# The decode half of a retention scan: a broadcast matmul with the decay on Pool, one-column output matmuls, and a new order in the first head

## The chip, the cores and the metric

One Trainium2 chip, all 8 cores, one program that every core runs on its own share of the data (no communication between cores). The metric is the device time of the slowest core in microseconds. Engine names are those of the profile: PE is TensorE's matmul side, PEld its weight loads, DVE VectorE, ACT ScalarE, POOL GpSimd, SP the engine that issues most DMAs.

## What is computed

One layer of a hybrid decoder for a prompt group (8 sequences of 2048 tokens, one for each core) and a sample group (128 single tokens, 16 for each core, each with its own retention state). Cut to what matters here:

```
xn = rms_norm(x);  q|k|v|g|... = xn @ w_in          # w_in 1024 x 10240
q, k = rotary(q), rotary(k) / 16                    # 4 heads, key 256, value 512
# prompt, chunks of 128 tokens, for every head:
o = (q k^T * intra_decay) v + (q S) * q_decay;  S = gamma^128 S + (k * k_decay)^T v
# sample, for each of 16 tokens b and every head:
S_b = gamma * S_b + k_b v_b^T;   o_b = q_b S_b      # S_b 256 x 512, read and written in fp32
branch_ret = (silu(g) * o * rsqrt(mean(o^2) + eps)) @ w_ret_o
# then gMLP branch, merge, w_o, SwiGLU (2816), a final rms_norm
```

Outputs are both y, the prompt's final states, the 16 x 4 new sample states and the gMLP v rows.

## The kernel before

Five hand-written instruction streams, one for each engine, are tied together by counting semaphores; `due` drops a wait that an earlier one on the same engine implies. Nothing is scheduled by a tool: the order on each engine is the order of the code.

The first third of the run is the retention scan. It has 64 steps, n = 0 to 63, step n being head h = n // 16 and chunk c = n % 16. A step of PE is, in order: the scores (L450) and two transposes of k (L456), the v projection of step n + 1 (`v_proj`, L314), the output of the chunk (L469, L474), the update for the prompt's state (L480, two matmuls into PSUM banks 4 and 5), in most steps half a pair of q/k projections for a later block (`qk_pair`, L307), in the first head one transposed tile of the normed input (`xn_t`, L285, which runs XAHEAD = 7 tiles ahead), the g projection of step n + 1 (`g_proj`, L314), and last the sample part. v and g share PSUM bank 2, so each waits until the other has been read out.

The sample part handles one of the core's 16 tokens in each step, token b = c. SP loads the state SD (512 KB) and stores the new one. POOL picks row c of k by a masked multiply (L1408), so that two small matmuls (L523, a pair in 16-row tiles) form the outer product k v^T in banks 4 and 5; DVE makes `SD = gamma * SD + PSUM` in one instruction over 1024 columns (`sample_state`, L1059), ACT casts it to bf16 (`sd_cast`, L782), and one step later two matmuls with 16-column weights (`sample_o`, L408, a pair in two column tiles) add that token's output row to bank 3. Once a head, the 16 rows are summed, squared, gated, transposed on PE (`gos_tr`, L395) and put in the tile GT.

The other engines' part of a step: DVE makes the masked scores (`scm`, L1109), `sample_state` of the last token, in the first head `x_norm` (L1028) of a tile, the state update S (L1143), the gate `go` (L1150), and where there is a q/k pair the rotary (L1044, L1045 read PSUM; L1051, L1052 read two SBUF tiles). ACT makes `kdt` (L830), `v_evac` (L745), a square with a sum for the output's rms (L848), `sd_cast`, in the first head `x_evac` (L738), then `g_evac` (L752), the bf16 copy of S (L874) and in the first head `x_square` (L732). POOL makes the rsqrt of the sum (`rstd`, L1385 and L1388), which `go` waits for; the k transposes of the next step wait for `go`, since both use bank 6. POOL also issues the weight loads (L1364).

A step without a q/k pair is called short below: c = 5, 8, 11 and 14 in heads 2 to 4, and a few at the end; in the first head c = 5, 8, 9 and 14.

## Time and profile before

| what | value |
|---|---|
| median of 3 runs | 1498.41 us (1498.12 to 1498.73) |
| the profiled execution's own time | 1498.54 us |
| its span on the slowest core (core 5) | 1497.0 us |
| spans of the 8 cores | 1493.1 to 1497.0 us |
| busy: PE, DVE, ACT, POOL | 97%, 47%, 35%, 14% |
| PE's share of the chain that ended last | 88% |

The scan takes the first 550 us or so, the rest is dense projections. Matmuls are pipelined and their ends are modelled: a row of eight matmuls lasts until its last one has drained, so the time that a piece of work takes on PE is read from its start to the start of the next row.

### The profile page before, as it was taken

The numbers are of one execution on the slowest core, as the hardware profiler recorded it, in microseconds if no ns is written. First come the engines' busy times: TensorE is split into PE (matmuls) and PEld (weight loads), VectorE is DVE, ScalarE is ACT, GpSimd is POOL, SyncE is SP. The second block draws the span as 40 slices with busy tenths as digits, with TensorE's granted clock in tenths as the row PEclk, the third lists the DMA queues.
The fourth block names the chain that finished last, engine by engine and source line by source line (L and its number), as shares of the span: only waits on it lengthen the run. The fifth ranks groups of instructions, "written<-read, shape, count | busy, mean of one in ns | idle before, by whom it ended". The sixth has DMA issues, their size and how long they took to land.

```text
span 1497.0 us, 23737 instructions; the slowest of 8 cores (1493.1 to 1497.0 us)
## 1 busy us (share of the span) xinstructions
PE 1456.5 (97%) x8140; PEld 740.6 (49%) x8140; DVE 706.0 (47%) x854; ACT 523.9 (35%) x921; POOL 215.9 (14%) x439
## 2 busy tenths in 40 slices
PE   6899999999999999999999999999999999999997
PEld 5344444444444445555555555455544555455543
DVE  2576667767666751111366744463233222322256
ACT  3666465465565461111444311253100111011122
POOL 1322122122222120000233200111000000000011
PEclk9999999999999999999999999999999999999999
DMA  9798579779968967050310443443252133030013
GB/s 195 178 253 210 178 179 219 177 192 211 228 177 190 223 188 128 1 85 1 59 29 1 82 62 57 85 141 57 33 82 37 20 57 49 9 56 1 1 73 155
DMA packets 132693, 163.07 MB, mean 109 GB/s; under 512 B 39200, under 2 KB 90784, under 8 KB 132576
## 3 DMA queue, kind: packets, MB, share of 16 engines
q1 hardware_dynamic: 85248, 114.89, 26.9%
q0 software_dynamic: 47328, 46.66, 22.1%
q8 instruction: 68, 1.11, 0.3%
q14 instruction: 49, 0.40, 0.1%
HBM read 155.63 MB, written 44.17 MB: 133 GB/s over the span
## 4 chain that ended last, share of the span: by engine, by line
PE 88%; DVE 4%; ACT 3%; issue 3%; POOL 1%; DMA 0%; DVEq 0%; ACTq 0%; SPq 0%; POOLq 0%
PE PS L314 12%; PE PS L713 11%; PE PS L698 10%; PE PS L702 10%; PE PS L386 7%; PE PS L307 7%; PE PS L654 4%; PE PS L617 4%; PE PS L608 4%; PE PS L374 4%; PE PS L561 3%; PE PS L575 3%; PE PS L480 2%; PE PS L474 1%; DVE MT L1044 1%
## 5 line engine op out<-in xcount | busy, mean ns | idle before, releaser
L314 PE MATMUL PS<-W,XT 128*128 128x512 bf16 (+1 forms) x1088 | 257.7, 380 | 1.4 <-ACT TM L752 1.0
L985 ACT ACTIVATE TM<-PS 128x384 f32<-128x384 f32 (+2 forms) x110 | 56.8, 516 | 346.1 <-PE PS L698 284.6
L1309 DVE TENSOR_TENSOR MT<-PS,TM 128x384 bf16<-128x384 f32 (+2 forms) x110 | 64.6, 587 | 239.0 <-PE PS L702 235.5
L698 PE MATMUL PS<-XT,W 128*128 128x384 bf16 (+2 forms) x880 | 171.5, 338 | 0.3 <-ACT XT L973 0.3
L702 PE MATMUL PS<-XT,W 128*128 128x384 bf16 (+2 forms) x880 | 171.5, 338 | 0.0
L713 PE MATMUL PS<-W,MT 128*128 128x512 bf16 (+1 forms) x748 | 162.3, 379 | 0.0
L314 PEld LDWEIGHTS PS<-W,XT 128*128 128x128 bf16 (+1 forms) x1088 | 99.8, 97 | 116.3 <-issue 9.2
L307 PE MATMUL PS<-XT,W 128*128 128x384 bf16 (+2 forms) x640 | 121.5, 344 | 3.5 <-DVE MT L1045 2.1
L702 PEld LDWEIGHTS PS<-XT,W 128*128 128x128 bf16 x880 | 86.1, 98 | 67.5
L698 PEld LDWEIGHTS PS<-XT,W 128*128 128x128 bf16 x880 | 85.9, 98 | 67.5 <-issue 0.7
L386 PE MATMUL PS<-GT,W 128*128 128x384 bf16 (+2 forms) x640 | 118.2, 338 | 0.0
L713 PEld LDWEIGHTS PS<-W,MT 128*128 128x128 bf16 (+1 forms) x748 | 72.3, 97 | 89.7 <-issue 2.6
L1385 POOL TENSOR_TENSOR stat<-stat,cstt 128x1 f32<-128x1 f32 (+1 forms) x119 | 23.9, 201 | 613.6 <-ACT TM L848 299.0
L1143 DVE SCALAR_TENSOR_TENSOR TM<-TM,PS 128x1024 f32<-128x1024 f32 x60 | 73.2, 1220 | 68.0 <-PE PS L480 68.0
L1318 DVE TENSOR_TENSOR GT<-PS,GT 128x1024 f32<-128x1024 f32 x48 | 58.8, 1225 | 75.7 <-PE PS L713 75.7
L307 PEld LDWEIGHTS PS<-XT,W 128*128 128x128 bf16 x640 | 63.4, 99 | 58.1 <-issue 7.7
L1095 DVE TENSOR_TENSOR MT<-PS,TM 128x384 bf16<-128x384 f32 (+2 forms) x40 | 23.5, 587 | 135.9 <-PE PS L386 135.1
L386 PEld LDWEIGHTS PS<-GT,W 128*128 128x128 bf16 x640 | 62.6, 98 | 49.2
L752 ACT ACTIVATE TM<-PS 128x512 bf16<-128x512 f32 x64 | 38.3, 598 | 137.4 <-PE PS L314 137.4
L1059 DVE SCALAR_TENSOR_TENSOR MT<-MT,PS 128x1024 f32<-128x1024 f32 x64 | 77.4, 1210 | 1.0 <-PE PS L523 1.0
L1388 POOL TENSOR_TENSOR stat<-stat,mhalf 128x1 f32<-128x1 f32 (+1 forms) x119 | 68.3, 574 | 17.3 <-POOL stat L1385 0.4
L794 ACT ACTIVATE TM<-PS 128x384 f32<-128x384 f32 (+2 forms) x40 | 20.6, 516 | 133.9 <-PE PS L374 131.7
(125 smaller groups left out, 1880.2 us busy)
## 6 DMA issues: line engine op xcount, KB each, us to landing
MT<-st_in SPq DMA_DIRECT2D x64, 512.0 KB, 5.5
rss<-MT SPq DMA_DIRECT2D x64, 512.0 KB, 4.1
W<-w_in POOLq DMA_DIRECT2D x16, 1024.0 KB, 13.7
W<-w_ffn_in POOLq DMA_DIRECT2D x10, 1024.0 KB, 13.7
GT<-xp SPq DMA_DIRECT2D x16, 512.0 KB, 9.4
TM<-xp SPq DMA_DIRECT2D x16, 512.0 KB, 3.5
yp<-TM SPq DMA_DIRECT2D x16, 512.0 KB, 2.7
TM<-cs SPq DMA_DIRECT2D x12, 384.0 KB, 4.9
```

The lines of the kernel that those rows point to most:

```text
L307: ins = eng.matmul(PS[:, u, 0:e - a], w[:, kc, kk * 256 + u * 128:kk * 256 + (u + 1) * 128], XT[:, kc, a:e], start=(kc == 0), stop=(kc == 7))
L314: ins = eng.matmul(PS[0:e - a, bank, :], XT[:, kc, a:e], w[:, kc, :], start=(kc == 0), stop=(kc == 7))
L374: ins = eng.matmul(PS[:, ba, 0:e - a], w[:, kc, fl * 128:(fl + 1) * 128], XT[:, kc, a:e], start=(kc == 0), stop=(kc == 7))
L386: ins = eng.matmul(PS[:, br, 0:e - a], w[:, kc, fl * 128:(fl + 1) * 128], GT[:, kh * 8 + kc, a:e], start=(kh == 0 and kc == 0), stop=(kh = ...
L608: ins = eng.matmul(PS[:, ba, 0:e - a], w[:, kc, fl * 128:(fl + 1) * 128], XT[:, kc, a:e], start=(kc == 0), stop=(kc == 7))
L698: ins = eng.matmul(PS[:, pr[0], 0:e - a], w[:, kc, (fl % 4) * 128:(fl % 4 + 1) * 128], XT[:, kc, a:e], start=(kc == 0), stop=(kc == 7))
L702: ins = eng.matmul(PS[:, pr[1], 0:e - a], w[:, kc, (fl % 4) * 128:(fl % 4 + 1) * 128], XT[:, kc, a:e], start=(kc == 0), stop=(kc == 7))
L713: ins = eng.matmul(PS[0:e - a, pr[j], :], MT[:, kc, a:e], w[:, kc, :], start=(kc == 0), stop=(kc == nk - 1))
L1059: STT(out=SD[n % 3], in0=SD[n % 3], scalar=GAM[n // NCH], in1=PS[:, 4:6, :], op0=ALU.mult, op1=ALU.add).then_inc(sst, 1)
L1143: STT(out=S, in0=S, scalar=CD[h], in1=PS[:, 4:6, :], op0=ALU.mult, op1=ALU.add).then_inc(s_up, 1)
L1309: TT(out=MT[:, un[2], a:e], in0=PS[:, pr[1], 0:e - a], in1=SL[gi % 3][:, 0:e - a], op=ALU.mult).then_inc(f_done, 1)
L1388: eng.tensor_tensor(out=st, in0=st, in1=mhalf[0:p, :], op=ALU.pow).then_inc(s_out, 1)
```

## The change

1. The sample increment. POOL's masked multiply and its tile `ksel` go. PE makes one matmul of 128 x 128 x 512 with `ident[:, c:c+1]` broadcast over 128 columns as weights and v of all 16 tokens (zeros in the other rows) as data: bank 4 then holds v_b in each of 128 partitions. DVE multiplies by k_b as a per-partition scalar and adds the state, in two instructions of 512 columns. The product gamma * SD is a new POOL instruction over 128 x 1024 fp32, `decay(n)`, which stands ahead of `rstd(n)` on POOL.
2. The sample output. `sample_o` has the state's 128 x 128 blocks as weights and one column of q as data: eight matmuls of one column in place of two of 512. DVE copies the four result columns (`sample_o_evac`). The output now lies transposed; `gos_tr` and its copy go, the sum of squares over partitions is made by four fp32 matmuls of 16 columns with broadcast weights once a head (`sample_ss`). The sample's g projection is 32 matmuls of 16 columns in place of 8 of 512 (`sample_g`), and the two transposes of k in `sample_v` go.
3. PSUM: g gets bank 3 for itself, so v no longer waits for g's read-out nor g for v's.
4. A fourth buffer SD, states loaded two steps ahead, not one; in the first head x is loaded two tiles earlier.
5. Order in the first head: `x_square` and `x_norm` run one tile further ahead; `x_square(c + 8)` stands behind `kdt` on ACT, `x_norm(c + 8)` behind `go` on DVE; at n = 11 the q/k pair and its rotary come before the v projection and before the update of S. At the start `x_square(7)` and `x_square(8)` come before the output square of step 0.
6. The two update matmuls (L480) are issued in the order (1, 0); only the second waits for `sample_state`.

The core of the diff:

```diff
@@ pe_program
-            if n == 1:
-                if due(v_ev, 1):
-                    eng.wait_ge(v_ev, 1)
-            else:
-                if due(g_ev, n):
-                    eng.wait_ge(g_ev, n)
+            if n == 2:
+                if due(g_ev, 1):
+                    eng.wait_ge(g_ev, 1)
+            if due(v_ev, n):
+                eng.wait_ge(v_ev, n)
...
-            token_proj(("g", n // NCH), 2, *tcol(n % NCH + 1), g_full)
+                if due(g_ev, n):
+                    eng.wait_ge(g_ev, n)
+            token_proj(("g", n // NCH), 2 if n == 0 else 3, *tcol(n % NCH + 1), g_full)
...
+        def sample_g(h):
+            w = wt(("g", h))
+            for f in range(4):
+                for kc in range(8):
+                    ins = eng.matmul(PS[:, 1, f * NS:(f + 1) * NS], w[:, kc, f * 128:(f + 1) * 128], XT[:, kc, 0:NS], start=(kc == 0), stop=(kc == 7))
+            ins.then_inc(gs_full, 1)
...
-            for hf in range(2):
-                ins = eng.matmul(PS[32 * hf:32 * hf + NS, 3, :], qsel[:, hf, b, :], SDb[n % 2][:, hf, :],
-                                 start=(b == 0), stop=(b == NCH - 1), tile_position=(0, 32 * hf))
+            if due(kq_ok, h + 1):
+                eng.wait_ge(kq_ok, h + 1)
+            if due(so_ev, n):
+                eng.wait_ge(so_ev, n)
+            if n < NCH and n + 1 + XAHEAD < NT:
+                if due(xt_ev, n + XAHEAD + 2):
+                    eng.wait_ge(xt_ev, n + XAHEAD + 2)
+            for j in range(4):
+                for hf in range(2):
+                    ins = eng.matmul(PS[:, 7, 256 + j:257 + j], SDb[n % 2][:, hf, j * 128:(j + 1) * 128], qsc[h % 2][:, hf, b:b + 1],
+                                     start=(hf == 0), stop=(hf == 1))
             ins.then_inc(so_full, 1)
+
+        def sample_ss(h):
...
+            for j in range(4):
+                ins = eng.matmul(PS[:, 7, 264:264 + NS], ones, sqs[:, j * NS:(j + 1) * NS], start=(j == 0), stop=(j == 3))
+            ins.then_inc(ss_full, 1)
...
+            if n == 11:
+                qk_pair(m + 1, qk_slot(n))
             if n + 1 < N:
                 v_proj(n + 1)
...
-            for hf in range(2):
-                r = 32 * hf
-                ins = eng.matmul(PS[:, 4 + hf, :], ksel[n % 2][r:r + NS, :], vbs[r:r + NS, :], start=True, stop=True, tile_position=(r, 0))
-            ins.then_inc(skv_full, 1)
+            eng.matmul(PS[:, 4, :], ident[:, c:c + 1].to_broadcast([128, 128]), vbs, start=True, stop=True).then_inc(svb_full, 1)
@@ act_program
         x_square(6)
+        x_square(7)
...
             eng.activation(out=kdt[n % 2], in_=bfbank(6)[:, 0:256], func=AF.Copy, scale=cst[:, 132 + h:133 + h]).then_inc(kd_ok, 1)
...
+            if h == 0 and c + XAHEAD + 1 < NT:
+                x_square(c + XAHEAD + 1)
             if n + 1 < N:
                 v_evac(n + 1)
@@ dve_program
-            STT(out=SD[n % 3], in0=SD[n % 3], scalar=GAM[n // NCH], in1=PS[:, 4:6, :], op0=ALU.mult, op1=ALU.add).then_inc(sst, 1)
+            if due(sdk, n + 1):
+                eng.wait_ge(sdk, n + 1)
+            if due(svb_full, n + 1):
+                eng.wait_ge(svb_full, n + 1)
+            for hf in range(2):
+                ins = STT(out=SD[n % NSD][:, hf, :], in0=PS[:, 4, :], scalar=ksc[h % 2][:, hf, b:b + 1], in1=SD[n % NSD][:, hf, :],
+                          op0=ALU.mult, op1=ALU.add)
+            ins.then_inc(sst, 1)
...
             STT(out=go[n % 2], in0=PS[:, 6, :], scalar=stat[:, 4 + n % 4:5 + n % 4], in1=sg[n % 3], op0=ALU.mult, op1=ALU.mult).then_inc(go_ok, 1)
-            if c == 1 and h > 0:
+            if h == 0 and c + XAHEAD + 1 < NT:
+                x_norm(c + XAHEAD + 1)
@@ pool_program
+        def decay(n):
+            if due(d_si[n % NSD], 16 * (n // NSD + 1)):
+                eng.wait_ge(d_si[n % NSD], 16 * (n // NSD + 1))
+            eng.tensor_scalar(out=SD[n % NSD], in0=SD[n % NSD], scalar1=GAM[n // NCH], scalar2=None, op0=ALU.mult).then_inc(sdk, 1)
...
-            eng.tensor_scalar(out=ksel[n % 2][0:48, :], in0=ksv[0:48, :], scalar1=eye[:, c:c + 1], scalar2=None, op0=ALU.mult).then_inc(ksel_ok, 1)
...
+            if n > 0:
+                decay(n)
+            if h == 0 and c + XAHEAD + 1 < NT:
+                i = c + XAHEAD + 1
                 rstd(i, trow(i), i % 4, eps0, x_sq, x_ve, x_rs)
...
             rstd(n, 128, 4 + n % 4, cst[:, 136 + h:137 + h], o_sq, o_ve, o_rs)
+            if n == 0:
+                decay(0)
@@ sp_program
+            if n == 0:
+                st_load(1)
+            if n + 2 < N:
+                st_load(n + 2)
```

How the instructions stand. The line numbers of the changed kernel differ from those of the one before.

PE, step 1 of the first head, before: scores and k transposes, v, output, state update, q/k pair, x tile, g, then the sample pair and the increment pair.

```order
L450 MATMUL PS<-MT 128x128 x2
L456 MATMUL PS<-identt,MT 128x128 x2
L314 MATMUL PS<-W,XT 128x512 x8
L469 MATMUL PS<-TM 128x512
L474 MATMUL PS<-TM,MT 128x512 x2
L480 MATMUL PS<-TM 128x512 x2
L307 MATMUL PS<-XT,W 128x384 x16
L285 MATMUL PS<-identt,GT 128x128 x8
L314 MATMUL PS<-W,XT 128x512 x8
L408 MATMUL PS<-MT,TM 16x512 x2
L523 MATMUL PS<-TM 128x512 x2
```

The same step in the changed kernel:

```order
L451 MATMUL PS<-MT 128x128 x2
L457 MATMUL PS<-identt,MT 128x128 x2
L311 MATMUL PS<-W,XT 128x512 x8
L472 MATMUL PS<-TM 128x512
L477 MATMUL PS<-TM,MT 128x512 x2
L487 MATMUL PS<-TM 128x512 x2
L304 MATMUL PS<-XT,W 128x384 x16
L284 MATMUL PS<-identt,GT 128x128 x8
L311 MATMUL PS<-W,XT 128x512 x8
L401 MATMUL PS<-TM,MT 128x1 x8
L528 MATMUL PS<-TM,identt 128x512
```

Only the last two rows differ: eight one-column matmuls and one of 512 stand where two and two of 512 stood.

ACT at the start of the scan, before: `x_square(6)`, the sample's v and k copies (L815 to L825), `kdt(0)`, `v_evac(1)`, `x_square(7)`, the output square, then four tiles of XT.

```order
L732 ACTIVATE GT,stat<-GT 128x1024
L815 CAST TM<-PS 16x512
L816 CAST TM<-PS 16x512
L824 ACTIVATE TM<-PS 16x128
L825 ACTIVATE TM<-PS 16x128
L830 ACTIVATE TM<-PS,cstt 128x256
L745 CAST TM<-PS 128x512
L732 ACTIVATE GT,stat<-GT 128x1024
L848 ACTIVATE TM,stat<-PS 128x512
L738 COPY XT<-PS 128x8x128 x4
```

In the changed kernel (L736 is `x_square`, L812 `kdt(0)`, L749 `v_evac(1)`, L823 the output square):

```order
L736 ACTIVATE GT,stat<-GT 128x1024 x2
L807 CAST TM<-PS 16x512
L812 ACTIVATE TM<-PS,cstt 128x256
L736 ACTIVATE GT,stat<-GT 128x1024
L749 CAST TM<-PS 128x512
L823 ACTIVATE TM,stat<-PS 128x512
L742 COPY XT<-PS 128x8x128 x4
```

The square of x tile 7 has moved ahead of `kdt(0)`, and that of tile 8 ahead of `v_evac(1)` and of the four tile copies; three small copies are gone.

DVE, a step with a q/k pair in the first head (step 3), before:

```order
L1109 SCALAR_TENSOR_TENSOR TM<-PS,cstt 128x128
L1059 SCALAR_TENSOR_TENSOR MT<-MT,PS 128x1024
L1028 SCALAR_TENSOR_TENSOR GT<-GT,stat 128x1024
L1143 SCALAR_TENSOR_TENSOR TM<-TM,PS 128x1024
L1150 SCALAR_TENSOR_TENSOR TM<-PS,stat,TM 128x512
L1044 TENSOR_TENSOR MT<-PS,TM 128x2x384
L1045 TENSOR_TENSOR MT<-PS,TM 128x2x384
L1051 TENSOR_TENSOR MT<-MT 128x384
L1052 TENSOR_TENSOR MT<-MT 128x384
```

In the changed kernel:

```order
L1096 SCALAR_TENSOR_TENSOR TM<-PS,cstt 128x128
L1032 SCALAR_TENSOR_TENSOR MT<-PS,TM,MT 128x512 x2
L1043 COPY TM<-PS 128x4
L1122 SCALAR_TENSOR_TENSOR TM<-TM,PS 128x1024
L1129 SCALAR_TENSOR_TENSOR TM<-PS,stat,TM 128x512
L997 SCALAR_TENSOR_TENSOR GT<-GT,stat 128x1024
L1013 TENSOR_TENSOR MT<-PS,TM 128x2x384
L1014 TENSOR_TENSOR MT<-PS,TM 128x2x384
L1020 TENSOR_TENSOR MT<-MT 128x384
L1021 TENSOR_TENSOR MT<-MT 128x384
```

`x_norm` (L1028, now L997) stands behind `go` (L1150, now L1129) and not ahead of the update of S; `sample_state` is two instructions, and the copy of four columns is new.

## Rows read from the trace of the kernel before

**Rows 1.** The page: busy time of each engine

```profile
PE 1456.5 (97%) x8140; PEld 740.6 (49%) x8140; DVE 706.0 (47%) x854; ACT 523.9 (35%) x921; POOL 215.9 (14%) x439
```

**Rows 2.** Busy by stretch: length, each engine (instructions), granted clock, DMA share, GB/s

```profile
75.00:100.00 25.00, 22.71 (x137) 11.14 (x135) 19.46 (x23) 17.47 (x29) 6.82 (x16) 1.00 0.96 257
...
150.00:175.00 25.00, 23.29 (x118) 10.34 (x117) 16.84 (x22) 10.19 (x17) 2.69 (x6) 0.93 0.43 129
```

**Rows 3.** Timeline of a short step in head 3: start us, length us, engine, line

```profile
352.25 1.89 PE L314 MATMUL PS<-W,XT 128*128 128x512 bf16 x8
...
353.98 0.38 PE L469 MATMUL PS<-TM 128*128 128x512 bf16 x1
...
354.94 0.60 ACT L848 ACTIVATE TM<-PS 128x512 bf16<-128x512 f32 x1
...
355.06 1.89 PE L314 MATMUL PS<-W,XT 128*128 128x512 bf16 x8
...
356.88 0.39 PE L408 MATMUL PS<-MT,TM 128*16 128x512 bf16 x2
356.92 0.75 DVE L1150 SCALAR_TENSOR_TENSOR TM<-PS,stat,TM 128x512 bf16<-128x512 f32 x1 [0.23 <-POOL stat L1388]
...
357.20 0.39 PE L523 MATMUL PS<-TM 16*128 16x512 bf16 x2
...
357.52 0.28 PE L450 MATMUL PS<-MT 128*128 128x128 bf16 x2
...
357.82 0.27 PE L456 MATMUL PS<-identt,MT 128*128 128x128 bf16 x2
```

**Rows 4.** Timeline of PE, head 4: four matmuls of 16 columns

```profile
454.74 0.25 PE L395 MATMUL PS<-identt,TM 16*128 16x16 bf16 x4
454.92 1.89 PE L314 MATMUL PS<-W,XT 128*16 128x512 bf16 x8
```

**Rows 5.** Timeline of PE, first head: x tiles, the first small and still early

```profile
11.84 0.34 PE L285 MATMUL PS<-identt,GT 16*128 16x16 bf16 x8 [2.84 <-DVE GT L1028]
...
98.07 0.61 PE L285 MATMUL PS<-identt,GT 128*128 128x128 bf16 x8 [0.90 <-DVE GT L1028]
```

**Rows 6.** Who PE waited for: us in total, times, longest

```profile
PE PS L469 <- ACT TM L830: 6.2, 13, 1.0
```

**Rows 7.** Timeline of a step with a q/k pair in the first head

```profile
84.00 0.29 PE L450 MATMUL PS<-MT 128*128 128x128 bf16 x2
...
86.67 0.38 PE L469 MATMUL PS<-TM 128*128 128x512 bf16 x1 [0.46 <-ACT TM L830]
...
87.38 1.29 DVE L1028 SCALAR_TENSOR_TENSOR GT<-GT,stat 128x1024 bf16<-128x1024 f32 x1 [1.44 <-POOL stat L1388]
...
89.71 0.75 DVE L1150 SCALAR_TENSOR_TENSOR TM<-PS,stat,TM 128x512 bf16<-128x512 f32 x1
...
90.69 0.96 DVE L1044 TENSOR_TENSOR MT<-PS,TM 128x768 f32<-128x768 f32 x1 [0.23 <-PE PS L307]
...
93.09 0.55 DVE L1052 TENSOR_TENSOR MT<-MT 128x384 bf16<-128x384 f32 x1
...
93.26 0.29 PE L450 MATMUL PS<-MT 128*128 128x128 bf16 x2
```

**Rows 8.** Timeline of PE: step 12 begins

```profile
155.24 0.27 PE L450 MATMUL PS<-MT 128*128 128x128 bf16 x2 [1.71 <-DVE MT L1052]
```

**Rows 9.** Timeline of step 0

```profile
37.26 1.28 DVE L1028 SCALAR_TENSOR_TENSOR GT<-GT,stat 128x1024 bf16<-128x1024 f32 x1
...
37.58 1.01 POOL L1385 TENSOR_TENSOR stat<-stat,cstt 128x1 f32<-128x1 f32 x1 [3.30 <-ACT GT L732]
...
41.39 0.38 PE L469 MATMUL PS<-TM 128*128 128x512 bf16 x1 [1.00 <-ACT TM L830]
...
42.38 1.06 ACT L732 ACTIVATE GT<-GT 128x1024 bf16<-128x1024 f32 x1 [0.66 <-DMA GT<-xp]
...
44.01 2.96 ACT L738 COPY XT<-PS 128x1024 bf16<-128x1024 bf16 x3
```

**Rows 10.** POOL groups by form, 175 to 550 us: busy, mean ns

```profile
L1408 POOL TENSOR_SCALAR TM<-TM,cstt 48x128 bf16<-48x128 bf16 x49 | 31.3, 639 | 15.4 <-ACT TM L825 15.0
...
L1385 POOL TENSOR_TENSOR stat<-stat,cstt 128x1 f32<-128x1 f32 x50 | 9.4, 189 | 256.6 <-ACT TM L848 256.6
```

More of the change, by code:

```diff
@@ L388, in a_unit @@
             ins.then_inc(r_full, 1)
-        def gos_tr(h):
-            tr = bfbank(7)[:, 512:576].rearrange("p (a b) -> p a b", b=NS)
-            if due(gos_ok, h + 1):
-                eng.wait_ge(gos_ok, h + 1)
-            for j in range(4):
-                ins = eng.transpose(tr[:, j, :], gos[0:NS, j * 128:(j + 1) * 128], ident[0:NS, 0:NS])
-            ins.then_inc(gos_t, 1)
         def sample_o(n):
@@ L475, in pe_program @@
             ins.then_inc(o_full, 1)
-            if due(sst, n):
-                eng.wait_ge(sst, n)
-            for hf in range(2):
+            for hf in (1, 0):
+                if hf == 0:
+                    if due(sst, n):
+                        eng.wait_ge(sst, n)
+                else:
+                    if due(s_up, n):
+                        eng.wait_ge(s_up, n)
                 ins = eng.matmul(PS[:, 4 + hf, :], kdt[n % 2][:, hf * 128:(hf + 1) * 128], vb[n % 3], start=True, stop=True)
@@ L482, in pe_program @@
             if c == 2 and h > 0:
-                gos_tr(h - 1)
+                sample_ss(h - 1)
             if n == 0:
@@ L491, in pe_program @@
                 xn_t(6, 7)
-            if qk_slot(n) is not None:
+            if qk_slot(n) is not None and n != 11:
                 qk_pair(m + 1, qk_slot(n))
@@ L530, in pe_program @@
         a_unit(2, 1)
-        gos_tr(3)
+        sample_ss(3)
         for k in range(3, 40):
@@ L1087, in a_mul @@
             if k == 15:
-                for i in range(3):
-                    if due(d_so[i], 16 * len(range(i, N, 3))):
-                        eng.wait_ge(d_so[i], 16 * len(range(i, N, 3)))
+                for i in range(NSD):
+                    if due(d_so[i], 16 * (N // NSD)):
+                        eng.wait_ge(d_so[i], 16 * (N // NSD))
                 if due(so_full, N):
@@ L1111, in dve_program @@
                 sample_state(n - 1)
-            if c == 1 and h > 0:
-                sample_sum(h - 1)
+            if c == 3 and h > 0:
+                sample_mean(h - 1)
+            if n > 1:
+                sample_o_evac(n - 2)
             if n == 0:
@@ L1116, in dve_program @@
                 x_norm(6)
-            if h == 0 and c + XAHEAD < NT:
-                x_norm(c + XAHEAD)
-            if c == 1:
-                if due(so_full, 16 * h):
-                    eng.wait_ge(so_full, 16 * h)
-                if due(d_d16, 16):
-                    eng.wait_ge(d_d16, 16)
-                if due(rot_ok, 10 * h + 1):
-                    eng.wait_ge(rot_ok, 10 * h + 1)
-                for hf in range(2):
-                    ins = TT(out=qsel[:, hf, :, :], in0=qkT[(5 * h) % 2][:, hf, 0:NS].unsqueeze(1).to_broadcast([128, NS, NS]),
-                             in1=d16[:].rearrange("p (a b) -> p a b", a=16), op=ALU.mult)
-                ins.then_inc(qsel_ok, 1)
+                x_norm(7)
+            if n == 11:
+                rotary(m + 1, qk_slot(n))
             if due(kv_full, n + 1):
@@ L1399, in pool_program @@
             eng.wait_ge(d_cst, 32)
-        for i in range(XAHEAD):
+        for i in range(XAHEAD + 1):
             rstd(i, trow(i), i % 4, eps0, x_sq, x_ve, x_rs)
@@ L1429, in pool_program @@
                     load_ar(0)
[L1430 removed]
+        sample_rstd(3)
         load_ro(1, 0)
@@ L1621, in sp_program @@
                 eng.wait_ge(d_y[i], 16 * len(range(i, NT, 3)))
-            if due(d_so[i], 16 * len(range(i, N, 3))):
-                eng.wait_ge(d_so[i], 16 * len(range(i, N, 3)))
+        for i in range(NSD):
+            if due(d_so[i], 16 * (N // NSD)):
+                eng.wait_ge(d_so[i], 16 * (N // NSD))
         if due(d_gmv, 16):
```

236 lines of the change are left out of this document (105 added, 131 removed).

## The prediction

> **What bounds the kernel.** The page first [rows 1]: PE is busy for 1456.5 of 1497.0 us, the others for under half. So an edit pays only if it takes work off PE or closes one of PE's gaps. By stretch [rows 2], PE is free for 2.3 of 25 us in the first head, and from 150 to 175 us its granted clock averages 0.93, so 1.75 us went to the lower of its two levels after an idle time. Later heads have almost no gaps. The first reading is therefore a count of PE's rows, the second a list of its waits in the first head.
>
> **A step outside the first head** [rows 3]. From the start of v to L469 are 1.73 us. The same eight matmuls for g last 1.82 until L408, so 0.09 is paid at the change to small tiles; L408 and L523 take 0.32 each. The sample part costs 0.73 us a step. The rows also show a second limit. The output square starts at 354.94, the gate ends at 357.67, and the next k transposes start at 357.82: in a short step PE's work and this loop are equally long, so less PE work there gains nothing. There are 15 such steps in heads 2 to 4, and 33 in which PE alone is the limit.
>
> **Sample output and increment.** The increment becomes one matmul of 512, an eighth of 1.73: 0.22 us. The output becomes eight one-column matmuls, each with a weight load of 128 columns. Nothing in the trace has one column. Nearest are four of 16 columns that take 0.18 us to the next row, 0.045 each [rows 4]. From below: four last 0.25 and eight 0.34 us [rows 4, 5], so 0.023 for each one more. From above: eight of 128 columns last 0.61, 0.076 each [rows 5]. I take 0.040, near the first, since that one has the change of tiles in it and this has none. 0.32 + 0.22 = 0.54, a saving of 0.19; the ends are a saving of 0.33 and a loss of 0.10. In 33 steps: 6.3 us.
>
> The Trainium skill (TensorE: Matmul & The Clock Gate, LDWEIGHTS) says that a weight load takes its columns divided by 1.2 GHz. By that, eight would take 0.86 us and a step lose 0.35. The trace disagrees: eight loads of 128 columns and their matmuls fit in the 0.61 us of rows 5.
>
> **Once a head.** `sample_g`: 32 at 0.04 = 1.3 for 1.73, 0.45 saved, 1.3 us for three heads. The four transposes of `gos_tr` (0.18 [rows 4]) and the two of k (0.15 at 0.076) save 1.0. The four fp32 matmuls of `sample_ss` have no row of their kind: between 0.1 us (0.023 each) and 1.7 (twice a matmul of 512 each). I take 0.8, the middle, so 3.2 for four heads. With the 6.3: **heads 2 to 4 and the last sum lose 5.4 us**.
>
> **DVE.** `sample_state` was one instruction of 1.21 us and becomes two of the form of L1150, 0.75 each [rows 3]: 0.2 to 0.3 us more, and about 0.1 for the copy. In heads 2 to 4 that is hidden; DVE has a fifth of a step free, and PE waits for the state only with the second update matmul, 0.2 us later than before. Without this cover it would be 0.3 a step.
>
> **POOL's decay, D.** The masked multiply, of 128 elements, takes 0.64 us, an addition of one element 0.19 [rows 10]. If all of the 0.64 is fixed, D is 0.64; if it grows with the elements, 0.19 + 8 x 0.45 = 3.8. I take 1.5, the geometric middle. D runs after `rstd` of the step before, and `rstd` is next wanted 4.8 us later even between short steps, so POOL itself is not late. Two steps of lead for the loads leave as long as before, since the decay needs the state one step sooner. The Trainium skill (GPSIMD Engine Reference, 3.1) has 1.8 cycles an element for one-input code: an estimate of 1.54 us, and the same sum.
>
> What counts is DVE. At 37.26 an `x_norm`, with two SBUF inputs, runs, and the POOL addition that starts at 37.58 takes 1.01 instead of 0.19 and ends 0.05 after it [rows 9, 10]. They exclude each other; the trace only shows DVE first. I take it that the other order holds too, so that a decay under way makes `x_norm` and the last two rotary instructions wait for its end; without that the forecast is 2 us lower. The Trainium skill (SBUF — State Buffer, SBUF: two separate sides) says the same: whoever is first holds the shared ports for its whole instruction. Rows 9 agree for the order they show.
>
> **First head, steps with a q/k pair** [rows 7]. A step is 9.26 us. PE waits 0.46 for `kdt`, which stands behind `x_square` on ACT; rows 6 have 6.2 us of this in 13 waits. The new order removes it: PE's work is then 9.26 - 0.46 - 0.19 = 8.6. What is late next is DVE's loop: L469 to `go` 3.04, `go` 0.75, `x_norm` now behind it 1.28, rotary 2.95 (90.69 to 93.64), masked scores and hand-over 0.45, together 8.5; a decay that starts with `go` adds D - 1.0. At D = 1.5 it is 9.0. Five steps gain 0.3 each: 1.5. Step 1 has 0.19 more of waits and gains 0.7.
>
> **Its other steps.** The three short ones (from 93.26 on) take 7.71 with 0.46 for `kdt` and 0.90 for `x_norm` [rows 5, 6]. ACT is busy 17.47 us in 25 [rows 2], about 6.2 a step, and its copy of the x tile now also releases `sample_o`; I take 6.8, so 0.9 each, 2.7. Step 2 loses the wait and `sample_g`'s excess: 1.2. Step 11: PE waited 1.71 us [rows 8] for its rotary at step 12; the pair now runs 3 us sooner, the rotary before S. S and `go` come later, which returns some 0.3 us; with the sample's 0.19 and small waits of 0.2 that end too, 1.8 net. The clock then stays up: 1.5 of the 1.75 us. Steps 10 and 12 to 15 gain 0.2 each, and step 0's sample work and transposes 0.4: 1.4. Sum of gains 10.8.
>
> **The start** goes the other way. `x_square(7)` waited for its DMA until 42.38 [rows 9]. Now `kdt(0)` waits behind it: 42.38, square 1.25, one copy 0.57, `kdt` 0.48, so L469 starts near 44.8, not 41.39. Behind come `x_square(8)`, `v_evac`, the output square; the tile copies that begin at 44.01 begin near 47.3. PE's next q/k pair is 3.3 us later; g(1) no longer waits for g(0) (0.84), which leaves 2.2. **First head: 10.8 - 2.2 = 8.6 us less.**
>
> **Sum.** 5.4 + 8.6 = 14.0. The profiled execution took 1498.54 us, 0.13 over the median: 1484.5, and 1484.4 on the median's scale. An effect under 0.2% (3 us) cannot be told from none.
>
> **Rivals.**
> 1. *The decay blocks DVE* (slower). D near 3.8: the first head's loop is 8.5 + 2.8 = 11.3 against 9.26, six steps +12; its short steps 8.3 against 7.71, +2; the rest of that head stays at about -2. In later heads the last rotary pair waits until 9.1 us into the step, not 8.0, the state gets late for the update matmul by 0.5 in 28 steps, +14, less the 5.4. Together +20: 1518. It decides from D = 3.0 on. For it: the only multiply on POOL has this slope if nothing of it is fixed. Against: the one-element power costs much of that too. Chance 0.14.
> 2. *The one-column matmuls cost 0.076*: +0.29 in some 43 steps is 12, `sample_g` 4 x 1.1 = 4: 1500, no change. By the skill's weight-load rule, 0.107 each: 1518 or more. Chances 0.05 and 0.03; rows 5 speak against the second.
> 3. *The first head is retimed, not shortened*: x tiles 7 and 8 land later, as more loads are queued at the start, and the waits for `kdt` come back as waits for DVE. Half of its gain goes, and some of PE's in short steps: 1491. For it: the start is already bound by DMA and ACT. Chance 0.17.
> 4. *All costs at the cheap end*: 0.023 a matmul (0.14 in 43 steps, 6), `sample_ss` 0.1 (3), D = 1 (3): 1473. Chance 0.13.
>
> The forecast has 0.48. Faster: 0.48 + 0.13 + 0.17 = 0.78; same 0.05; slower 0.14 + 0.03 = 0.17. The range reaches from rival 4 to just over rival 2's first case, 1473 to 1501; rival 1 and the weight-load rule, 0.17, stay outside. The forecast's own range is 1478 to 1489.
>
> **What would show it.** Right: eight rows of L401 lasting 0.3 us to L528, L528 0.22; the waits of PE L472 for ACT near zero but for one of 4 us at step 0; `x_norm` waiting for POOL; no low clock at 155 us; short steps in later heads still 5.6 us. Wrong: a decay row over 3 us, PE waiting for `sample_state` or masked scores in every pair step, L401 over 0.6 us, or first-head steps still 9.2.

## The result and the profile of the changed kernel

The changed kernel takes **1484.47 us** (median of 4 runs, 1481.55 to 1486.55). The kernel before took 1498.41 us beside it. The ratio is 0.9907, with a 95% interval of 0.9895 to 0.9919: faster by 0.9%, or 14 us. In some executions of any of these kernels the cores of one die show a lower granted clock and take longer; every median and ratio below leaves those out. The forecast was 1484.4. The profiled execution took 1485.52 us, with a span of 1484.0 us on core 7. The sum came out, but several of its parts did not, in opposite directions.

The page's busy line, against [rows 1]:

```profile
PE 1434.5 (97%) x8564; PEld 757.8 (51%) x8564; DVE 722.0 (49%) x978; ACT 511.5 (34%) x897; POOL 366.6 (25%) x443
```

PE has 22 us less work and the span is only 13 us shorter, so some 9 us came back as waits. POOL has 151 us more: 179 for the decay, less the masked multiplication of [rows 10]. The decay is the group L1376 in POOL's groups by form (name, form, count, busy us, mean ns, idle ahead of it). Below it are the power of the output's rstd and the power on the sample's 128x16:

```profile
L1376 POOL TENSOR_SCALAR MT<-MT 128x1024 f32<-128x1024 f32 x48 | 133.9, 2791 | 32.8 <-DMA MT<-st_in 32.2
L1371 POOL TENSOR_TENSOR stat<-stat,mhalf 128x1 f32<-128x1 f32 x112 | 66.4, 593 | 16.1 <-POOL stat L1368 0.2
L1376 POOL TENSOR_SCALAR TM<-TM 128x1024 f32<-128x1024 f32 x16 | 45.5, 2842 | 3.4 <-DMA TM<-st_in 3.4
...
L1381 POOL TENSOR_TENSOR stat<-stat,mhalf 128x16 f32<-128x16 f32 x4 | 11.7, 2928 | 16.5 <-DVE stat L1050 16.5
```

The new sample part, in the timeline of PE in the first head (it answers to L408 and L523 of [rows 3] and to [rows 4, 5]):

```profile
68.81 0.34 PE L401 MATMUL PS<-TM,MT 128*128 128x1 bf16 x8
69.01 0.38 PE L528 MATMUL PS<-TM,identt 128*128 128x512 bf16 x1
69.23 0.27 PE L451 MATMUL PS<-MT 128*128 128x128 bf16 x2
```

Read the starts, not the lengths. Eight one-column matmuls, each with its load of 128 columns, take 0.20 us until L528 starts, 0.025 each, and the increment takes 0.22. So the sample part costs 0.42 us in place of 0.73.

A step can be measured from one scores row to the next (L450 before, L451 after). That gives, in us, for steps 0 to 15:

```
first head, before  18.37 9.58 8.53 9.26 9.26 7.71 9.25 9.26 7.71 7.71 9.04 11.30 9.92 8.41 5.59 7.84
first head, after   21.80 10.96 7.38 8.22 14.00 6.32 8.85 8.29 6.32 6.01 8.63 9.73 8.23 8.03 5.34 7.56
head 3, before       8.25 8.19 8.47 8.18 8.19 5.59 8.29 8.18 5.59 9.14 9.51 6.05 8.30 8.29 5.71 7.74
head 3, after        7.34 7.83 7.03 7.77 10.23 5.24 8.23 7.83 5.74 8.90 9.49 6.03 8.08 8.03 5.33 7.57
```

One step of each head is much longer: step 4, with 14.00, 9.86, 10.23 and 11.71 us in heads 1 to 4, for 9.26 and three times 8.19. PE's waits point at it (us in total, times, longest):

```profile
PE PS L472 <- DVE TM L1096: 13.5, 12, 3.1
...
PE PS L472 <- ACT TM L812: 3.9, 1, 3.9
PE PS L457 <- DVE TM L1129: 3.7, 13, 0.6
```

The waits for ACT of [rows 6] are gone but for the one of the start. In their place PE waits for L1096, the masked scores, which DVE hands over late. Why they are late is in the timeline of head 3, around step 4:

```profile
326.29 0.17 DVE L1050 TENSOR_TENSOR stat<-PS,cstt 128x16 f32<-128x16 f32 x1
...
326.61 2.93 POOL L1381 TENSOR_TENSOR stat<-stat,mhalf 128x16 f32<-128x16 f32 x1 [1.92 <-DVE stat L1050]
...
329.52 0.18 POOL L1368 TENSOR_TENSOR stat<-stat,cstt 128x1 f32<-128x1 f32 x1
329.84 0.54 POOL L1371 TENSOR_TENSOR stat<-stat,mhalf 128x1 f32<-128x1 f32 x1
330.62 0.75 DVE L1129 SCALAR_TENSOR_TENSOR TM<-PS,stat,TM 128x512 bf16<-128x512 f32 x1 [1.70 <-POOL stat L1371]
...
333.67 2.77 POOL L1376 TENSOR_SCALAR MT<-MT 128x1024 f32<-128x1024 f32 x1 [3.29 <-DMA MT<-st_in]
333.78 1.33 DVE L1020 TENSOR_TENSOR MT<-MT 128x384 bf16<-128x384 f32 x1
...
335.04 0.55 DVE L1021 TENSOR_TENSOR MT<-MT 128x384 bf16<-128x384 f32 x1
...
336.09 0.38 PE L472 MATMUL PS<-TM 128*128 128x512 bf16 x1 [1.95 <-DVE TM L1096]
```

From top to bottom: POOL's power on 128x16 stands ahead of the step's own rstd, so `go` starts 1.70 us late. The sample's two gatings follow it on DVE. Behind them the rotary, late by then, meets the decay that POOL has just begun, after waiting 3.29 us for its state, and an instruction of 0.56 us takes 1.33. PE gets its masked scores 1.95 us late.

POOL does not hold DVE up until its own end. The decay runs from 333.67 to 336.44, but L1020 is done at 335.11, and L1021, which also has two SBUF inputs, takes its usual 0.55 us beside the decay. In the four places where a decay stretched L1020 (at 88.31, 213.81, 333.78 and 363.68 us), it ended 1.44 or 1.45 us after the decay's start, whenever it had begun itself: some 0.9 us of holding and its own 0.56.

The first head adds another cause (DVE, POOL and PE near 84 us):

```profile
84.53 0.75 DVE L1129 SCALAR_TENSOR_TENSOR TM<-PS,stat,TM 128x512 bf16<-128x512 f32 x1 [3.26 <-DMA GT<-TM]
...
88.31 1.25 DVE L1020 TENSOR_TENSOR MT<-MT 128x384 bf16<-128x384 f32 x1
...
90.54 0.38 PE L472 MATMUL PS<-TM 128*128 128x512 bf16 x1 [3.10 <-DVE TM L1096]
...
91.97 4.44 PE L304 MATMUL PS<-XT,W 128*128 128x384 bf16 x16
```

Here `go` waits for the transposing DMA of the step before last, which must leave its buffer. After PE's idle 3.10 us the granted clock is low: L304, 2.76 us at the high level, takes 4.44.

Step 1 of this head is longer too, 10.96 us for 9.58:

```profile
57.96 1.28 DVE L997 SCALAR_TENSOR_TENSOR GT<-GT,stat 128x1024 bf16<-128x1024 f32 x1
...
62.02 0.34 DVE L1096 SCALAR_TENSOR_TENSOR TM<-PS,cstt 128x128 bf16<-128x128 f32 x1
...
62.61 0.38 PE L472 MATMUL PS<-TM 128*128 128x512 bf16 x1 [2.23 <-DVE TM L1096]
```

`x_norm` now stands between `go` and the rotary, and so ahead of these masked scores. The same wait, of 2.2 us or more, is in every kernel below that has the new order; with the old order PE does not wait for these scores, and step 1 takes 9.76 us.

Busy by stretch (us, engines, granted clock, DMA share, GB/s), of which the first two answer to [rows 2]:

```profile
75.00:100.00 25.00, 21.39 (x141) 11.21 (x139) 18.09 (x26) 14.03 (x23) 10.72 (x11) 0.93 1.06 233
150.00:175.00 25.00, 24.34 (x155) 12.19 (x154) 20.03 (x31) 14.62 (x26) 12.53 (x12) 1.00 0.76 180
38.00:58.00 20.00, 14.04 (x70) 7.67 (x69) 4.72 (x6) 8.64 (x14) 10.62 (x11) 0.66 0.77 239
```

The low clock of 150 to 175 us is gone, as forecast. In this execution there is one at 75 to 100 in its place; when the same kernel ran again, that stretch had 1.00. At the start the clock is lower than before: 0.66 from 38 to 58 us (0.74 in the other execution), for 0.91.

### The profile page after: what moved, and what is told of

It is laid out like the page before. It is cut to its first block, busy times and chain, and to the rows that moved or that the text cites. A ratio compares the mean times of both kernels' runs of the same rounds, so it can differ in the third digit from the quotient of the medians.

```text
span 1484.0 us, 24727 instructions; the slowest of 8 cores (1477.7 to 1484.0 us)
## 1 busy us (share of the span) xinstructions
PE 1434.5 (97%) x8564; PEld 757.8 (51%) x8564; DVE 722.0 (49%) x978; ACT 511.5 (34%) x897; POOL 366.6 (25%) x443
## 4 chain that ended last, share of the span: by engine, by line
PE 83%; DVE 7%; DMA 4%; issue 3%; ACT 1%; POOL 1%; DVEq 0%; SPq 0%; POOLq 0%; ACTq 0%
PE PS L717 11%; PE PS L702 10%; PE PS L706 10%; PE PS L311 9%; PE PS L384 8%; PE PS L304 6%; PE PS L658 4%; PE PS L372 4%; PE PS L612 4%; PE PS L621 4%; PE PS L565 4%; PE PS L579 3%; DMA GT<-TM 2%; PE PS L487 2%; DMA W<-w_in 2%
## 5 line engine op out<-in xcount | busy, mean ns | idle before, releaser
L311 PE MATMUL PS<-W,XT 128*128 128x512 bf16 (+1 forms) x1056 | 249.0, 379 | 0.9 <-DMA W<-w_in 0.9
L954 ACT ACTIVATE TM<-PS 128x384 f32<-128x384 f32 (+2 forms) x110 | 56.8, 516 | 346.1 <-PE PS L702 284.6
L1376 POOL TENSOR_SCALAR MT<-MT 128x1024 f32<-128x1024 f32 x48 | 133.9, 2791 | 32.8 <-DMA MT<-st_in 32.2
L304 PE MATMUL PS<-XT,W 128*128 128x384 bf16 (+2 forms) x640 | 123.5, 348 | 3.7 <-DVE MT L1014 2.5
L304 PEld LDWEIGHTS PS<-XT,W 128*128 128x128 bf16 x640 | 63.8, 100 | 55.9 <-issue 10.0
L1347 POOL DMA_DIRECT2D W<-w_ffn_in x12 | 10.5, 875 | 291.0 <-PE PS L702 182.4
```

The costliest lines, as they stand in the source:

```text
L304: ins = eng.matmul(PS[:, u, 0:e - a], w[:, kc, kk * 256 + u * 128:kk * 256 + (u + 1) * 128], XT[:, kc, a:e], start=(kc == 0), stop=(kc == 7))
L311: ins = eng.matmul(PS[0:e - a, bank, :], XT[:, kc, a:e], w[:, kc, :], start=(kc == 0), stop=(kc == 7))
L1376: eng.tensor_scalar(out=SD[n % NSD], in0=SD[n % NSD], scalar1=GAM[n // NCH], scalar2=None, op0=ALU.mult).then_inc(sdk, 1)
```

## The experiments

Each kernel was timed in five rounds beside the kernel before, in three groups of four on one chip each. The changed kernel again in the first group gives the point to compare with. The second and third group are on other chips and have no changed kernel of their own, so there the ratios to the kernel before are compared. 0.2% (3 us) is about what one such comparison can tell.

**The changed kernel again.** 

> The changed kernel again, as the yardstick on this chip. Both theories: 1481 to 1487 us, ratio to before 0.990 to 0.992.

Measured: 1484.76 us, ratio 0.9903 (0.9888 to 0.9917). Step 4 of the heads takes 10.62, 12.68, 11.97 and 9.81 us. The same place again, and its length differs by 1.7 to 3.4 us between the two executions.

**No decay.** This kernel leaves out the multiplication of the sample's state by its decay.

```diff
-            if n > 0:
-                decay(n)
-            if due(sdk, n + 1):
-                eng.wait_ge(sdk, n + 1)
+            if due(d_si[n % NSD], 16 * (n // NSD + 1)):
+                eng.wait_ge(d_si[n % NSD], 16 * (n // NSD + 1))
```

> The changed kernel without POOL's decay (the factor gamma is left out, so the sample states and outputs are not the reference's). Theory 1 (a late decay holds the rotary's two-SBUF instructions and with them the masked scores): PE's 12 waits of L472 for DVE L1096, 13.5 us in the changed kernel, fall under 3 us, with the low clock after the 3.1 us wait gone, so 10 to 14 us less than the changed kernel: 1471 to 1475. Rival (those waits come from DVE's longer chain, not from POOL): the waits stay, under 3 us gained: 1482 to 1485.

Measured: 1481.56 us, 0.9888 (0.9873 to 0.9903): 3.2 us less by the medians, 2.2 by the ratios, at the edge of what can be told. PE still waits 11.2 us for the masked scores, in 11 waits. DVE's L1020 is back at 0.56 us everywhere. So the decay is not what most of the new waits come from.

**The one-column matmuls twice.** Twice the work in L401, and nothing else.

```diff
-            for j in range(4):
+            for j in (0, 1, 2, 3, 0, 1, 2, 3):
```

> The changed kernel with each step's eight one-column matmuls made twice (same result). Theory 1 (0.025 us for each, on PE's path in all but the 15 short steps): 64 x 0.20 = 13 us if every step pays, 10 if the short ones hide it: 1494 to 1498. Rival (they are hidden under waits that PE has anyway): under 4 us more.

Measured: 1488.83 us, 0.9942 (0.9922 to 0.9961): 4.1 us more by the medians, 5.8 by the ratios. Sixteen take 0.40 us in the timeline, 0.025 each again, so 12.8 us of work were added, and a third to a half of it shows. The steps tell where: 7.34 becomes 7.54, 7.77 becomes 7.97 and 5.24 becomes 5.39, but steps 6 and 10 to 13 of head 3 stay within 0.05 us. PE waited there already, and its waits shrink: in step 10 the one for the masked scores goes from 0.35 to 0.15 us. Neither theory had that in its numbers.

The 5.39 of the short step says less than it seems to. The scores are issued ahead of the k transposes, and these wait for `go`. From one pair of transposes to the next, in step 5 of head 3, the kernel before, the changed one and this one take:

```profile
352.05 0.27 PE L456 MATMUL PS<-identt,MT 128*128 128x128 bf16 x2
357.82 0.27 PE L456 MATMUL PS<-identt,MT 128*128 128x128 bf16 x2
...
342.37 0.27 PE L457 MATMUL PS<-identt,MT 128*128 128x128 bf16 x2
348.05 0.27 PE L457 MATMUL PS<-identt,MT 128*128 128x128 bf16 x2 [0.28 <-DVE TM L1129]
...
343.55 0.27 PE L457 MATMUL PS<-identt,MT 128*128 128x128 bf16 x2
349.22 0.27 PE L457 MATMUL PS<-identt,MT 128*128 128x128 bf16 x2
```

That is 5.77, 5.68 and 5.67 us, with 0.73, 0.42 and 0.62 us of sample work. The loop through square and gate sets the length of a short step, and PE's work does not.

**The first head in its old order.** The sample part is the new one; the squares, the normalizing, the rotary of step 12 and the start are as before.

```diff
-            if h == 0 and c + XAHEAD + 1 < NT:
-                x_square(c + XAHEAD + 1)
             if n + 1 < N:
                 v_evac(n + 1)
...
                 eng.copy(out=Sb, in_=S).then_inc(sb_ok, 1)
+            if h == 0 and c + XAHEAD + 1 < NT:
+                x_square(c + XAHEAD + 1)
```

> The changed kernel with the first head's old order: x_square, x_norm, the rstd of the x tiles, the q/k pair at step 11 and the start as in the kernel before. Theory 1 (the reordering gave 10.8 us and cost 2.2 to 3.4 at the start, and new waits for the decay ate part of it): 3 to 7 us slower than the changed kernel, 1488 to 1492. Rival (the reordering gave nothing net, all comes from PE's sample work): within 2 us of the changed kernel.

Measured: 1487.37 us, 0.9930 (0.9917 to 0.9943): 2.6 us more by the medians, 4.0 by the ratios. The first head's steps 3 to 9 are then 9.25, 9.45, 7.72, 9.25, 9.26, 7.72 and 7.71, as before the change: with the old order the cheaper sample part gains nothing there. PE waits again for ACT's L809, 8.0 us in 9 waits. So the new order is what lets the first head gain, and the whole of it, with what it costs at the start and in step 1, is worth 3 to 4 us.

**A third buffer for the gated output.**

```diff
-    go = [view(TMf, 16384 + 1024 * i, [DV], BF16) for i in range(2)]
+    go = [view(TMf, o, [DV], BF16) for o in (16384, 17408, 26624)]
-            STT(out=go[n % 2], ...
+            STT(out=go[n % 3], ...
```

> The changed kernel with a third buffer for the gated output, so that DVE's gating of step n waits for the transposing DMA of step n-3 and no longer of step n-2. Theory DMA (the waits for the masked scores come from DVE waiting for a late transposing DMA, 5.0 us in two places after the change, 3.3 of it at 84 us, ahead of PE's wait of 3.10 at 90.5 us): the wait at 90.5 and with it the low clock behind it go, and the one at 215.7 in head 2 too, so 3 to 5 us less, 1479.5 to 1481.5, and DVE's gating waits for no DMA any more. Theory power (the one wait per head comes from POOL's power on 128x16, 2.93 us, which stands ahead of the power on 128x1 that the gating needs): the waits at 215.7, 336.1 and 456.8 stay (1.6, 2.0, 2.1 us), and only the first head can gain, so 1481.5 to 1484.5.

Measured: 1481.47 us, 0.9891 (0.9876 to 0.9905), 1.8 us less by the ratios, which could be nothing. DVE's gating waits for no DMA any more, and step 4 of the first head takes 9.03 us. In heads 2 to 4 step 4 stays long: 9.46, 11.87 and 9.80.

That the first head's step 4 follows this wait is seen better across the kernels, as the transposing DMA is not equally late in each execution. With two buffers, waits of 3.26, 3.25, 2.23, 2.02 and 1.13 us go with steps of 14.00, 12.97 (no decay), 10.62, 10.40 (matmuls twice) and 9.45 us (old order). The two kernels below that keep two buffers had no such wait in their profiled execution, and 9.35 and 9.12 us.

**The power behind the step's own.**

```diff
-            if c == 3 and h > 0:
-                sample_rstd(h - 1)
             rstd(n, 128, 4 + n % 4, cst[:, 136 + h:137 + h], o_sq, o_ve, o_rs)
+            if c == 3 and h > 0:
+                sample_rstd(h - 1)
...
-            if c == 3 and h > 0:
+            if c == 5 and h > 0:
                 sample_gate(h - 1)
```

> The changed kernel with POOL's power on the sample's 128x16 behind the step's own power on 128x1 (step 3 of heads 2 to 4), and DVE's two gatings of the sample moved from step 3 to step 5, in which no rotation stands; buffers of the gated output as they are. Theory power: the gating of step 3 starts 1.7 us earlier, the rotation behind it 1.7 + 0.5 us, and PE's waits of 1.6, 2.0 and 2.1 us for the masked scores go, but for some 1.3 us in head 2 where the transposing DMA ends late as well: 4.0 to 5.5 us less, 1479 to 1480.5. Theory DMA: the gating waits for the DMA in place of the power, 0 to 1.5 us less, 1483 to 1484.8.

Measured: 1479.19 us, 0.9879 (0.9862 to 0.9895), 3.6 us less than the changed kernel by the ratios. Step 4 of heads 2 to 4: 9.09, 8.33, 10.10. DVE waits 3.3 us for the transposing DMA, in 3 waits. Two of them stand ahead of the step 4 of heads 2 and 4, of 1.07 and 2.08 us; head 3, the shortest, has none.

**Both.** 

> Both edits: third buffer of the gated output, and POOL's power on 128x16 behind the step's own with the sample's gating in step 5. Both theories: the waits for the masked scores of 1.6, 2.0 and 2.1 us in heads 2 to 4 and of 3.1 us in the first head go, 6 to 9 us less than the changed kernel, 1475.5 to 1478.5. If they are only two names for one wait, the two gains alone do not add: both together then are no better than the better one of them by over 0.5 us. A third theory, the transfer of the states itself (DMA busy 1.05 of the stretch from 80 to 92 us), would leave 2 us or more of PE's waits for the masked scores, with DVE waiting for a state in their place.

Measured: 1476.51 us, 0.9857 (0.9840 to 0.9873), some 7 us less than the changed kernel by the ratios. Alone they gave 1.8 and 3.6, so the gains add, within what can be told. Step 4 now takes 9.53 us in the first head and 8.33, 8.33 and 8.34 in the others. PE's waits, in the same columns as above (L1099 is here the line of the masked scores):

```profile
PE PS L472 <- DVE TM L1099: 5.6, 9, 2.2
...
PE PS L472 <- ACT TM L815: 2.4, 1, 2.4
```

The wait of 2.2 us is that of step 1.

Both theories of the waits hold, each for its own: the late transposing DMA and the power ahead of the gating. Where the two met, removing either one left the other in its place.

**The squares of tiles 7 and 8 where they stood.**

```diff
-        x_square(7)
         for n in range(N):
...
+            if n == 0:
+                x_square(7)
             eng.activation(out=sq, in_=PS[:, 6, :], func=AF.Square, ...
...
                 x_evac(6, 7)
+                x_square(8)
```

> The changed kernel with ACT's squares of tiles 7 and 8 where they stood before (7 ahead of the square of the output in step 0, 8 behind the copies of x into XT), and no others moved. Step 0 takes 21.8 us from its scores to those of step 1 in the changed kernel and took 18.4 before. Theory (the two squares, 1.3 us each with their read, and what they wait for, stand ahead of the chain of step 0): 2.5 to 3.5 us less, 1481 to 1482, with PE's wait of 3.94 us at 42.5 us down to about 1.0 as before the change. Rival (the change of the start only moves the wait from 42 us to the row of evacuations behind it): 0 to 1 us less, 1483.5 to 1484.8, with the scores of step 1 still at 58 us.

Measured: 1480.24 us (1478.95 to 1483.28), 0.9893 (0.9873 to 0.9912), 1.5 us less by the ratios. PE's wait of 3.94 us is 1.09, and step 0 takes 19.09 us for 21.80. PE then waits 2.94 us for ACT's copies into XT two rows on, and step 1 takes 12.64 us for 10.96. Counted from the start of the span, step 3 begins at 74.84 us here, in the three kernels below with the same edit at 75.2 to 75.8, and at 76.1 to 78.2 in the seven executions with both squares moved ahead. The start's price is 1 to 3 us at that point, and less in the end.

**The decay alone, in the kernel before.**

```diff
-            STT(out=SD[n % 3], in0=SD[n % 3], scalar=GAM[n // NCH], in1=PS[:, 4:6, :], ...
+            STT(out=SD[n % 3], in0=SD[n % 3], scalar=1.0, in1=PS[:, 4:6, :], ...
...
+            if n > 0:
+                decay(n)
             rstd(n, 128, 4 + n % 4, cst[:, 136 + h:137 + h], o_sq, o_ve, o_rs)
```

> The kernel before, with nothing but the decay of the sample's state moved to POOL: a multiplication of 128x1024 in place, ahead of each step's rstd, and DVE's update multiplies by 1.0 in its place; three state buffers as before. If the price of the decay is the prediction's 1.5 us or less, as the rival term says with a decay of 2.8 us that lies in POOL's idle time, the time is 1498 to 1500. If it is what leaving the decay out of the changed kernel gave back (2.3 to 2.6 us), it is 1500 to 1501.5. If a decay of 2.8 us holds up DVE in most steps, as the prediction's rival 1 has it, it is 1505 or more, with DVE operations of 0.56 us stretched behind the decay in most steps.

Measured: **1559.00 us**, 1.0395 (1.0379 to 1.0411), 60 us slower than the kernel before. The first two expectations miss. The third has the time in its range but not the mechanism: a decay stretches an instruction of DVE ten times in the scan, by 0.6 to 0.9 us, and not in most steps. POOL's group and who DVE waited for:

```profile
L1393 POOL TENSOR_SCALAR MT<-MT 128x1024 f32<-128x1024 f32 x64 | 181.4, 2834 | 145.3 <-DMA MT<-st_in 135.5 <-ACT TM L848 9.8
```

```profile
DVE TM L1150 <- POOL stat L1388: 75.8, 36, 9.1
```

The decay lasts what it lasts in the changed kernel, but POOL waits 135.5 us for states, where the changed kernel's waits 35.6. The rstd of the output stands behind it in POOL's program and waits with it, so `go` is late by up to 9.1 us. One step of each later head shows it best (the granted clock from 218 to 232 us is 0.88):

```profile
218.00 0.75 DVE L1150 SCALAR_TENSOR_TENSOR TM<-PS,stat,TM 128x512 bf16<-128x512 f32 x1 [4.09 <-POOL stat L1388]
...
219.30 3.31 POOL L1393 TENSOR_SCALAR MT<-MT 128x1024 f32<-128x1024 f32 x1
...
223.36 0.58 PE L469 MATMUL PS<-TM 128*128 128x512 bf16 x1 [2.46 <-DVE TM L1109]
```

That step takes 13.21 us for 8.47. The kernel has three state buffers and the changed one four. That the fourth, and the loads that it lets start a step sooner, make the difference is argued from these waits; the changed kernel with three was not run.

**Third buffer, power and start at once.** 

> The changed kernel with three edits at once: third buffer of the gated output, POOL's power on 128x16 behind the step's own with the sample's gating in step 5, and the squares of tiles 7 and 8 where they stood before. If the gains are of different waits they add: 1476.5 less the 1.2 to 2.0 us that the squares alone gave, 1474.5 to 1475.5. If the start is caught up by the transfer of x or by the clock, it is 1476 to 1477.

Measured: 1476.52 us, 0.9846 (0.9832 to 0.9861). The ratio is 0.0011 under that of the two without the start, which is less than can be told; the medians are equal. The profiled executions show why so little is left. Step 3 begins 3.0 us sooner than with the two edits (75.18 for 78.18), and step 5 gives it back, with 10.30 us for 6.43:

```profile
86.50 2.78 POOL L1381 TENSOR_SCALAR MT<-MT 128x1024 f32<-128x1024 f32 x1 [6.38 <-DMA MT<-st_in]
...
91.23 0.75 DVE L1134 SCALAR_TENSOR_TENSOR TM<-PS,stat,TM 128x512 bf16<-128x512 f32 x1 [2.50 <-POOL stat L1376]
...
97.30 0.59 PE L472 MATMUL PS<-TM 128*128 128x512 bf16 x1 [2.89 <-DVE TM L1101]
```

A decay that waited for its state holds up the rstd and so `go`: what the kernel before does with POOL's decay, here with four buffers. One execution does not say how often it happens.

**The same, with the decay on ACT in heads 2 to 4.**

```diff
+            if n >= 16:
+                if due(d_si[n % NSD], 16 * (n // NSD + 1)):
+                    eng.wait_ge(d_si[n % NSD], 16 * (n // NSD + 1))
+                eng.mul(out=SD[n % NSD], in_=SD[n % NSD], mul=GAM[h]).then_inc(sdk2, 1)
```

> As the three edits together, and in heads 2 to 4 the decay on ACT behind its cast of the state, with POOL's left in head 1. If POOL's decay still costs something by the lock with DVE (1.33 us for an operation of 0.56), 0.5 to 1.5 us less than the three edits, 1473 to 1474.5. If it lies in slack now that the power has gone from ahead of the gating, the same within 0.5. If ACT's 1.04 us more in each step makes the copies late that PE waits for (it has some 3 us of idle time in a step of 7.3), 1 to 5 us more.

Measured: **1472.96 us**, 0.9824 (0.9810 to 0.9839), 3.6 us less than with POOL's decay on the same chip (3.3 by the ratios), and faster than both kernels of this study: 26.5 us under the kernel before. Step 4 of heads 2 to 4 takes 7.83 us, not 8.33, and step 6 8.20, not 8.57. ACT does it in 1.06 us and has the room:

```profile
L835 ACT ACTIVATE MT<-MT 128x1024 f32<-128x1024 f32 x36 | 38.1, 1058 | 0.0
```

**The normalizing behind the rotary.**

```diff
-            if h == 0 and c + XAHEAD + 1 < NT:
-                x_norm(c + XAHEAD + 1)
...
                 rotary(m + 1, qk_slot(n))
+            if h == 0 and c + XAHEAD + 1 < NT:
+                x_norm(c + XAHEAD + 1)
```

> As the three edits together, and DVE's normalizing of the next tile of x (1.28 us) behind the rotation in place of ahead of it, in the first head. If DVE's lateness is what PE's wait of 2.24 us for the masked scores of step 2 (near 62 us) comes from, that wait goes to about 1.0 and those of 0.45 and 0.81 us go: 1.5 to 2.5 us less than the three edits, 1472.5 to 1473.5. If the transposes of x then come late in their place, 0 to 2 us more.

Measured: 1479.37 us, 0.9864 (0.9844 to 0.9883), slower than the three edits by 2.8 us. The expectation was a wait near 62 us cut from 2.24 to about 1.0; it is 3.62, and step 1 of the first head gets longer, 13.68 us for 10.96. The edit could not do what it was for: the normalizing now stands behind the rotary, but still ahead of the next step's masked scores. The profiled execution also shows something that has nothing to do with the edit, in step 9 of head 2:

```profile
241.84 2.78 POOL L1381 TENSOR_SCALAR MT<-MT 128x1024 f32<-128x1024 f32 x1 [7.11 <-DMA MT<-st_in]
...
244.59 0.19 POOL L1373 TENSOR_TENSOR stat<-stat,cstt 128x1 f32<-128x1 f32 x1
...
245.73 0.75 DVE L1134 SCALAR_TENSOR_TENSOR TM<-PS,stat,TM 128x512 bf16<-128x512 f32 x1 [3.22 <-POOL stat L1376]
...
246.62 0.37 PE L457 MATMUL PS<-identt,MT 128*128 128x128 bf16 x2 [3.34 <-DVE TM L1134]
```

A state came late, the decay began late, rstd waited behind it, and PE stood for 3.34 us. The step took 14.79 us for 9.09. It is the mechanism of the decay in the kernel before again, with four buffers. How much of the 2.8 us is the edit's stays open.

## Why the total was right and its parts were not

- **The one-column matmul** was mis-sized: 0.025 us, forecast 0.040 with 0.023 as the lower bound. The sample part saves 0.31 us a step, not 0.19. `sample_g` follows the same rate: its 32 matmuls take 0.81 us to the next row (73.21 to 74.02), forecast 1.3. The nearest row had a change of tiles in it, and I credited too little of its 0.045 to that.
- **Which steps gain** was right for the short ones. The sign that I named, short steps still at 5.6 us, failed: by their scores rows they went from 5.59 to 5.24 or less. But from k transposes to k transposes step 5 takes 5.68 us for 5.77, and 5.67 with the matmuls doubled, so the loop does bound them, and the 0.28 us that PE is early ends as a wait for L1129. What missed is step 10 of heads 2 to 4, counted as bound by PE: it moved by 0.02 us, as PE waits 0.35 us there for masked scores.
- **`sample_ss`**: forecast 0.8 us, taken as the middle of 0.1 and 1.7. It takes 0.89 (320.42 to 321.31).
- **Heads 2 to 4** lose 7.6 us up to their last scores row, forecast 5.4. The cheaper matmuls add to it, and so do waits of PE that had no term: 0.33 us in step 0 of each head and 0.23 and 0.21 in step 2, which are gone, 2.3 us in all. Against it stands step 4, with 7.2 us more than before in the three heads together. This step had no term at all: I costed the decay on POOL and not the power on 128x16, and did not ask what is queued behind it there. The two experiments that moved the power late show it as the cause.
- **The decay** lasts 2.79 us, forecast 1.5 by a middle of two far ends, and close to the 3.0 from which rival 1 was to decide. Leaving it out of the changed kernel gives back 2.2 to 3.2 us, moving it to ACT in the improved one 3.3 to 3.6. I took it that a decay under way holds DVE until its end. It holds it for some 0.9 us of 2.77: L1020 at 333.78 starts 0.11 us after the decay and ends 1.33 us before it. The two errors hide each other. With D = 2.79 the forecast's own loop would be 8.5 + 1.8 = 10.3 us a step; steps 3, 6 and 7 of the first head take 8.22, 8.85 and 8.29. That the shorter hold is the whole difference is argued, not shown. The Trainium skill (SBUF — State Buffer, SBUF: two separate sides) has whoever is first hold the ports for the whole instruction. With POOL first, the trace agrees that DVE is held up, and disagrees on how long: 0.9 us, and the measurement decides. The Trainium skill (GPSIMD Engine Reference, 3.1) gave the estimate of 1.54 us; the trace has 2.79, and the measurement decides.
- **The first head** loses 3.1 us, and what comes ahead of it 1.8, forecast 8.6. Steps 0, 1 and 4 take 9.6 us more than before, where the forecast had 2.2 more for the start, 0.4 less for the sample and transposes of step 0, and 1.0 less for steps 1 and 4. The 2.2 has a slip of its own: 3.3 less 0.84 is 2.5, which would have made the sum 13.7. The other steps lose 12.6, forecast 9.4. The start cost 3.4 in step 0 (2.4 in the other execution), with the low clock, though the step also began 1.8 us sooner. Step 1 runs at the high clock; its 1.4 us are the wait behind `x_norm`, which the forecast did not count for this step. Step 4 is the late transposing DMA, then the hold-up by POOL, then the clock. How much of its 14.00 us a third buffer takes off depends on how late that DMA is: the same kernel took 10.62 the next time. So rival 3, a first head retimed and not shortened, was partly right as well: the old order costs only 2.6 to 4.0 us more.
- **Rival 1** was not decided by the lock. What makes a decay on POOL dangerous is that it waits for a DMA ahead of the rstd. That priced the decay at 60 us where POOL, with three buffers, had 135.5 us of such waits.

That the sum was met within 0.1 us is luck: its errors cancel. With cheaper matmuls, waits gone that had no term and no long step 4 the change would have been worth some 21 us, as the kernel with both buffer and power mended shows (0.9857). The waits took about 7 of them back.
